# Expert weights of a two-layer decoder step in pieces of 8 KB, with buffers used and released in pairs

## What was changed

Each transfer still brings 2 MB into one buffer, but with two experts in place of four and 8 KB that lie together for each expert and partition in place of 4 KB: four rows of gate or up, two rows of down. Two neighbouring buffers hold the same rows of the four experts of a gang, and TensorE waits for both, works through both and counts them as done once. All counts on `unit_done` are halved. The order of the features over partitions changes with the pieces, in the gather and in the transposes of the hidden values alike. The diff, cut to its core:

```diff
+    PAIRS = UNITS // 2
...
-            return ring_slot(l, n % RING).rearrange("p (j k n) -> p j k n", j=GANG, k=per)
+            return ring_slot(l, n % RING).rearrange("p (j k n) -> p j k n", j=GANG // 2, k=per)
...
-        gate_rows = I["w_gate"].rearrange("l g e (u p k) f -> u p (l g e) (k f)", u=4, p=P)
-        up_rows = I["w_up"].rearrange("l g e (u p k) f -> u p (l g e) (k f)", u=4, p=P)
-        down_rows = I["w_down"].rearrange("l g e (u p) d -> u p (l g e) d", p=P)
+        gate_rows = I["w_gate"].rearrange("l g e (u p k) f -> u p (l g e) (k f)", u=2, p=P)
+        up_rows = I["w_up"].rearrange("l g e (u p k) f -> u p (l g e) (k f)", u=2, p=P)
+        down_rows = I["w_down"].rearrange("l g e (u p k) d -> u p (l g e) (k d)", u=2, p=P)
...
-                    part, e = n % UNITS, bass.ds(gang * GANG + l * NE, GANG)
-                    rows = (gate_rows, up_rows, down_rows)[part // 4][part % 4]
-                    sp.dma_start(ring_slot(l, n % RING).rearrange("p (j n) -> p j n", j=GANG), rows[:, e, :]).then_inc(S(f"ring{n % RING}_in{l}"), 16)
+                    part = n % UNITS
+                    e = bass.ds(gang * GANG + l * NE + part % 2 * (GANG // 2), GANG // 2)
+                    rows = (gate_rows, up_rows, down_rows)[part // 4][part % 4 // 2]
+                    sp.dma_start(ring_slot(l, n % RING).rearrange("p (j n) -> p j n", j=GANG // 2), rows[:, e, :]).then_inc(S(f"ring{n % RING}_in{l}"), 16)
...
-                        sp.wait_ge(S(f"unit_done{l}"), ii * (2 * UNITS) + (n + 1))
+                        sp.wait_ge(S(f"unit_done{l}"), ii * (2 * PAIRS) + (n // 2 + 1))
...
-                            last = mm(ps[:, k // 4, (k % 4) * P:(k % 4 + 1) * P], pairs_of_x(t)[:, k // 2, :, k % 2],
+                            last = mm(ps[:, k // 4, (k % 4) * P:(k % 4 + 1) * P], rows_of_x(t)[:, k // 4, :, k % 4],
...
-                def unit(n, turn, x, banks):
+                def pair(n, turn, x, banks):
...
-                    w = ring_weights(l, n, 2 if part < 8 else 1)
-                    ks = [2 * (part % 4), 2 * (part % 4) + 1] if part < 8 else [part - 8]
-                    pe.wait_ge(S(f"ring{r}_in{l}"), turn * (16 * 2 * UNITS // RING) + 16 * (n // RING + 1))
-                    for i, k in enumerate(ks):
+                    per = KC // 2 if part < 8 else 2
+                    w = [ring_weights(l, n + half, per) for half in range(2)]
+                    u = part % 4 // 2
+                    for half in range(2):
+                        pe.wait_ge(S(f"ring{r + half}_in{l}"), turn * (16 * 2 * UNITS // RING) + 16 * (n // RING + 1))
+                    for k in range(per):
                         for c, bank in enumerate(banks):
                             for j in range(GANG):
-                                last = mm(ps[j * CAP:(j + 1) * CAP, bank, :], x[:, k, j * CAP:(j + 1) * CAP],
-                                          w[:, j, i, c * HALF:(c + 1) * HALF], start=(part % 4 == 0 and i == 0),
-                                          stop=(part % 4 == 3 and i == len(ks) - 1))
+                                last = mm(ps[j * CAP:(j + 1) * CAP, bank, :], x[:, u * per + k, j * CAP:(j + 1) * CAP],
+                                          w[j // 2][:, j % 2, k, c * HALF:(c + 1) * HALF], start=(u == 0 and k == 0),
+                                          stop=(u == 1 and k == per - 1))
                     last.then_inc(S(f"unit_done{l}"), 1)
...
-                            for u in range(4):
-                                unit(odd * UNITS + u, turn, XG, [2])
+                            for u in (0, 2):
+                                pair(odd * UNITS + u, turn, XG, [2])
```

More of the change, by code:

```diff
@@ L398, in ring_done @@
                 def ring_done(r):
-                    sp.wait_ge(S(f"unit_done{l - 1}"), rm1 * (GANGS * UNITS) + (GANGS * UNITS - RING + r + 1))
+                    sp.wait_ge(S(f"unit_done{l - 1}"), rm1 * (GANGS * PAIRS) + (GANGS * PAIRS - RING // 2 + r // 2 + 1))
                 for n in sorted(range(start, start + SLOTS), key=lambda n: ring_order(l, n)):
@@ L473, in _ @@
                     for n in range(2 * UNITS):
-                        sp.wait_ge(S(f"unit_done{l}"), ii * (2 * UNITS) + (n + 1))
+                        sp.wait_ge(S(f"unit_done{l}"), ii * (2 * PAIRS) + (n // 2 + 1))
                         load_unit(n + RING, (ii * 2 + (n + RING) // UNITS) % GANGS)
                 for n in range(2 * UNITS - RING):
-                    sp.wait_ge(S(f"unit_done{l}"), rm1 * (GANGS * UNITS) + ((GANGS - 2) * UNITS + n + 1))
+                    sp.wait_ge(S(f"unit_done{l}"), rm1 * (GANGS * PAIRS) + ((GANGS - 2) * PAIRS + n // 2 + 1))
                     load_unit(n + RING, GANGS - 2 + (n + RING) // UNITS)
@@ L923, in scatter, with rows_of_x @@
                         last.then_inc(S(f"scat{l}"), 1)
-                def pairs_of_x(t):
-                    return X[0:ROWS[t], t, :].rearrange("t (u p k) -> t u p k", u=KC // 2, k=2)
+                def rows_of_x(t):
+                    return X[0:ROWS[t], t, :].rearrange("t (u p k) -> t u p k", u=2, k=KC // 2)
                 def gather(it):
@@ L968, in moe @@
                             pe.wait_ge(S(f"ht{l}"), it + 1)
-                            for u in range(4):
-                                unit(odd * UNITS + u, turn, XG, [2])
+                            for u in (0, 2):
+                                pair(odd * UNITS + u, turn, XG, [2])
                             gather(it + 1)
                             pe.wait_ge(S(f"h_ready{l}"), it + 1)
-                            for u in range(4):
-                                unit(odd * UNITS + 4 + u, turn, XG, [3])
+                            for u in (0, 2):
+                                pair(odd * UNITS + 4 + u, turn, XG, [3])
                             pe.wait_ge(S(f"y_sb{l}"), it + 1)
@@ L980, in moe @@
                             for f in range(DE // P):
-                                last = tr(ps[:, 2, f * P:(f + 1) * P], HS[:, f * P:(f + 1) * P], ident)
+                                last = tr(ps[:, 2, f * P:(f + 1) * P], HS.rearrange("c (u p k) -> c u p k", u=2, k=2)[:, f // 2, :, f % 2], ident)
                             last.then_inc(S(f"ht_ps{l}"), 1)
@@ L990, in moe @@
                             pe.wait_ge(S(f"ht{l}"), it + 2)
-                            for u in range(4):
-                                unit(odd * UNITS + 8 + u, turn, HT, [4, 5])
+                            for u in (0, 2):
+                                pair(odd * UNITS + 8 + u, turn, HT, [4, 5])
                 pe.wait_ge(S(f"y_sb{l}"), rm1 * GANGS + (GANGS + 1))
@@ L1208, in moe @@
                         it = rd * GANGS + p
-                        act.wait_ge(S(f"unit_done{l}"), it * UNITS + 4)
+                        act.wait_ge(S(f"unit_done{l}"), it * PAIRS + 2)
                         act.wait_ge(S(f"h_ready{l}"), it + 1)
                         fn(SG, ps[:, 2, :], ACT.Silu).then_inc(S(f"sg{l}"), 1)
-                        act.wait_ge(S(f"unit_done{l}"), it * UNITS + 8)
+                        act.wait_ge(S(f"unit_done{l}"), it * PAIRS + 4)
                         move_gathered(it + 1)
@@ L1217, in moe @@
                         fn(PWT, ps[:, 6, 0:NT], ACT.Copy).then_inc(S(f"pwt_sb{l}"), 1)
-                        act.wait_ge(S(f"unit_done{l}"), it * UNITS + 12)
+                        act.wait_ge(S(f"unit_done{l}"), it * PAIRS + 6)
                         fn(Y, ps[:, 4:6, :].rearrange("p j n -> p (j n)"), ACT.Copy).then_inc(S(f"y_sb{l}"), 1)
@@ L1542, in moe @@
                         dve.wait_ge(S(f"sg{l}"), it + 1)
-                        dve.wait_ge(S(f"unit_done{l}"), it * UNITS + 8)
+                        dve.wait_ge(S(f"unit_done{l}"), it * PAIRS + 4)
                         tt(HS, SG, ps[:, 3, :], ALU.mult).then_inc(S(f"h_ready{l}"), 1)
```

## What the kernel has to compute

```python
for gi in range(N_GROUPS):
    hid = (jax.nn.silu(jnp.einsum('nd,edf->nef', xt, w_gate[gi]))
           * jnp.einsum('nd,edf->nef', xt, w_up[gi]))
    out = out + jnp.einsum('nef,efd->nd', hid * combine[:, gi, :, None], w_down[gi])
```

## Baseline

| | |
|---|---|
| time, median of 3 | 1882.28 us |
| the profiled execution, its own time | 1885.03 us |
| its span | 1883.3 us |
| TensorE matmul busy | 1482.2 us, 79% |
| VectorE busy | 413.3 us, 22% |
| ScalarE busy | 259.8 us, 14% |
| granted TensorE clock, mean | 0.899 of full speed |
| moved by DMA | 535.17 MB, mean 284 GB/s |
| HBM read | 521.75 MB |
| chain that ended last | PE 49%, DMA 35%, SyncE's queue 8%, VectorE 4%, ScalarE 3% |

### Profiler output for the unedited kernel

One profiled execution on the slowest core, in us unless ns is written; L12 is line 12 of the kernel. 1 busy time (PEld: TensorE's weight loads), 2 busy tenths in 40 slices (PEclk: granted clock), 3 DMA queues, 4 the chain that ended last, 5 costly groups with the idle time before them and its releaser, 6 DMA issues.

```text
span 1883.3 us, 21663 instructions
## 1 busy us (share of the span) xinstructions
PE 1482.2 (79%) x9042; PEld 783.4 (42%) x9042; DVE 413.3 (22%) x954; ACT 259.8 (14%) x502; POOL 116.0 (6%) x266
## 2 busy tenths in 40 slices
PE   8999998789765776667599998996988767666763
PEld 6675566445321222122375554574453222222220
DVE  1135234141101110111411342332321111011104
ACT  2222112110000000000122211122000000000001
POOL 5112100000000000000020111000000000000000
PEclk9999999777988989899799978997867899989997
DMA  8335645665999999999633435464739999999993
GB/s 285 135 116 169 185 179 180 243 248 212 409 409 410 410 409 410 409 410 409 248 113 111 137 119 186 143 236 152 317 143 409 409 409 410 410 410 409 410 410 142
DMA packets 167249, 535.17 MB, mean 284 GB/s; under 512 B 5582, under 2 KB 23054, under 8 KB 167184
## 3 DMA queue, kind: packets, MB, share of 16 engines
q1 hardware_dynamic: 163296, 522.08, 72.0%
q0 software_dynamic: 2160, 5.89, 1.1%
q10 hardware_dynamic: 1728, 6.29, 1.0%
HBM read 521.75 MB, written 12.49 MB: 284 GB/s over the span
## 4 chain that ended last, share of the span: by engine, by line
PE 49%; DMA 35%; SPq 8%; DVE 4%; ACT 3%; issue 1%; DVEq 0%; ACTq 0%; POOL 0%
PE ps L636 12%; DMA scr<-in_w_up 9%; SPq L438 8%; DMA MEMB<-in_w_gate 8%; DMA scr<-in_w_gate 7%; PE ps L691 6%; PE ps L670 6%; DMA W<-in_w_up 5%; PE ps L954 5%; PE ps L934 3%; DMA W<-in_w_down 3%; PE ps L651 2%; PE ps L784 2%; DMA W<-in_w_gate 1%; PE ps L803 1%
## 5 line engine op out<-in xcount | busy, mean ns | idle before, releaser
L954 PE MATMUL ps<-W,scr 128*32 128x512 f32 x1536 | 211.7, 685 | 126.5 <-DMA W<-in_w_gate 69.6
L636 PE MATMUL ps<-XT,W 128*128 128x288 f32 x896 | 227.9, 417 | 3.5 <-ACT XT L1044 2.2
L636 PEld LDWEIGHTS ps<-XT,W 128*128 128x128 f32 x896 | 174.2, 196 | 53.9 <-ACT XT L1044 3.0
L934 PE MATMUL ps<-scr,X 128*128 128x128 f32 (+1 forms) x864 | 177.4, 341 | 0.0
L1544 DVE TENSOR_TENSOR scr<-scr,ps 128x512 f32<-128x512 f32 x16 | 11.0, 688 | 750.4 <-PE ps L954 750.4
L954 PE MATMUL ps<-scr 128*32 128x512 f32 x768 | 99.0, 641 | 84.9 <-DMA scr<-in_w_gate 30.5
L954 PEld LDWEIGHTS ps<-W,scr 128*32 128x32 f32 x1536 | 46.5, 120 | 276.1 <-DMA W<-in_w_gate 104.9
L934 PEld LDWEIGHTS ps<-scr,X 128*128 128x128 f32 (+1 forms) x864 | 136.7, 214 | 51.4 <-issue 24.3
L954 PE MATMUL ps<-MEMB,scr 128*32 128x512 f32 x768 | 107.3, 702 | 30.0 <-DMA MEMB<-in_w_gate 30.0
L670 PE MATMUL ps<-W,MEMB 128*128 128x512 f32 x256 | 116.4, 609 | 0.8 <-ACT MEMB L1071 0.8
L954 PEld LDWEIGHTS ps<-scr 128*32 128x32 f32 x768 | 21.8, 113 | 161.3 <-DMA scr<-in_w_gate 46.3
(11 more groups left out here) (286 smaller groups left out, 1368.8 us busy)
## 6 DMA issues: line engine op xcount, KB each, us to landing
W<-in_w_gate SPq DMA_DIRECT2D x32, 2048.0 KB, 23.8
W<-in_w_up SPq DMA_DIRECT2D x32, 2048.0 KB, 23.7
W<-in_w_down SPq DMA_DIRECT2D x32, 2048.0 KB, 23.9
scr<-in_w_gate SPq DMA_DIRECT2D x16, 2048.0 KB, 23.7
MEMB<-in_w_up SPq DMA_DIRECT2D x16, 2048.0 KB, 23.8
scr<-in_w_down SPq DMA_DIRECT2D x16, 2048.0 KB, 23.7
MEMB<-in_w_gate SPq DMA_DIRECT2D x16, 2048.0 KB, 23.6
scr<-in_w_up SPq DMA_DIRECT2D x16, 2048.0 KB, 24.1
```

Of the source, the lines that this page charges most:

```text
L636: last = mm(bank[:, 0:NT], w[:, k, c * P:(c + 1) * P], XT[:, k, :], start=(k == 0), stop=(k == KC - 1))
L934: last = mm(ps[:, k // 4, (k % 4) * P:(k % 4 + 1) * P], pairs_of_x(t)[:, k // 2, :, k % 2], PG[0:ROWS[t], t, :, :].rearrange("p j c -> p ( ...
L954: last = mm(ps[j * CAP:(j + 1) * CAP, bank, :], x[:, k, j * CAP:(j + 1) * CAP], w[:, j, i, c * HALF:(c + 1) * HALF], start=(part % 4 == 0 ...
```

## Timing with the edit

The kernel needs nearly the same time, 0.23% less.

The changed kernel takes 1879.34 us, the median of 14 runs (1876.22 to 1883.31), against 1883.41 us for the kernel before (14 runs): a ratio of 0.9977, with a 95% interval of 0.9969 to 0.9984. That is 4 us faster, where 18 were forecast.

What follows compares the result with a forecast made beforehand. The prediction took DMA transfers to bound the expert stages. Its sum was 1882.3 - 28 (faster transfers) + 8 (pairs) = 1862 us; it forecast 1864 us, range 1856 to 1889.

Steps and rivals of the forecast that it cites:

- The transfers set the pace and would reach 423 GB/s with pieces of 8 KB: Expert stages: DMA engines full at 410 GB/s; 8 KB pieces give about 423, so two layers save 28 us.
- The gather of 8.75 us plus a pair fits in that: Between head and tail of a stage, later releases cost nothing: transfers land 24 us after issue, covering gather plus pair.
- The pairs cost 8 us: Head and tail of each expert stage: pairs release and start later, 2.1 + 2.0 us per layer, 8 us in all.
- The rival named in the forecast: Expert stages: 8 KB carried as two of 4 KB, or memory capped at 410 GB/s: 1890 us; slower given 0.14.

## Looking back

### Why the prediction was wrong in size

The forecast was 1864 us, the time 1879.3. The direction was right and the time lies in the range, but the gain is 4 us and not 18. (The forecast's own sum comes to 1862 us, a gain of 20; it gives no reason for the 2 us between.) A stage here is the time from the first to the last expert matmul of a layer. Point by point:

**The transfers set the pace and would reach 423 GB/s with pieces of 8 KB: right.** They ran at 421 GB/s where they had run at 410, with all DMA engines full both times. The forecast drew a line through the time of a 2 KB and of a 4 KB piece on one DMA engine; at 8 KB it gave 310 ns, and 421 GB/s are 311 ns. The line's slope is 75.2 ns for 2 KB, which is 27.2 GB/s for an engine and 436 GB/s for sixteen. The Trainium skill, page "DMA: Bandwidth & Descriptors", section "Where 436 GB/s comes from", gives 435 GB/s as the ceiling of the 16 SBUF ports; the 410 and 421 GB/s of the traces lie below it, and the slope comes to nearly the same. From the first refill to the last landing a stage took 454.3 us before and 442.2 us in the changed kernel with the gather's old step put back: 12.2 us a stage, 24.4 in all, where 28 were forecast.

**"The gather of 8.75 us plus a pair fits in that": this is the step that failed.** A gather collects the tokens of the next four experts while the transfers issued before it keep the DMA busy. The forecast took its length from the kernel before and put this term at nothing. But the diff also changes how the gather reads its weight operand: with four weight rows in a partition, the token columns that belong together lie 16 bytes apart and no longer 8. A weight load of 128 columns took 302 ns at the least instead of 187, a gather 15.3 us instead of 8.75, and over the kernel TensorE had 102 us more of gather (279.1 against 177.4). Given to the kernel before by itself, this step made the same 15.3 us gather and cost 8.5 us (1892.0 against 1883.5); taken back alone in the changed kernel, it returned the 8.75 us gather and shortened the two stages by 11 us. It acts at the head of a stage. There the ring gets nothing back during the gather, and the DMA, which had 20 us of work queued, stood empty for 4.5 us of the 24.4 between two refills. Another 1 us comes from the first refill, which leaves later. In the long middle, where the DMA engines stay full at 421 GB/s, the 57 us of added busy time in 390 cost nothing. Nor does the slow gather cost anything at the tail: the chain that ended last runs through TensorE there, which is late for the last buffers, yet from the last landing to the end it took 5.1 to 5.3 us with the wide step and 5.0 to 5.5 with the old one.

The Trainium skill, page "SBUF — State Buffer", section "Door 1: The DMA port swizzle (why `[64,N]` ≈ `[32,N]`)", speaks of lines of 16 bytes in SBUF and says that full bandwidth needs "≥2 hits per line". The trace agrees at the upper clock: steps of 4 and 8 bytes, with four and two floats in a line, load in medians of 189 and 196 ns, a step of 16 bytes, with one, in 303 to 333 ns. At the lower clock the three steps load alike (282 to 334 ns). The same passage puts the free step at 4 fp32; here a step of 4 floats was the slow one, and the measurement decides.

**The pairs cost 8 us: right in kind, too small at the tail.** With the pairs alone in the kernel before, the time went up by 9.7 us (1893.2), and the two profiled stages by 13.5 us. In the changed kernel with the gather's old step they take 10.8 us of the stages. The terms of the sum were 2.1 us at the head and 2.0 at the tail of each stage. At the head the first refill left 5.8 us after the start instead of 3.6 (mean of four stages): 2.2 us, as forecast, though neither of the two times was the 4.2 or 2.1 us of the forecast, since TensorE works there at the lower clock before the change too. At the tail 5.2 us passed from the last landing to the end instead of 2.0: 3.2 us. The forecast had doubled the 1.97 us that the last buffer takes at the full clock. But TensorE idled for the last pair and then did its first matmuls at the lower clock: 4.95 us at a granted clock of 0.73, and in the kernel before with pairs 6.2 us at 0.59, for work that takes 3.6 us at 1.00.

**The sum in the profiled stages.** Both stages together took 2.5 us less than before (917.5, the mean of two traces, against 920.0). The rate gives 24.4 us. The pairs take 10.8 of them, the wide step 11.1. Against the forecast's 20, that is 3.6 from the rate, 2.8 from the pairs and 11.1 from the gather. By the medians of whole runs the wide step costs only 3 to 5 us in the presence of the pairs; why the two measures differ is open.

**The main cause,** then: the gain of the longer pieces is there, some 24 us, and the change gives it back in about equal parts, through weight loads that are 1.7 times slower for a 16-byte step of the gather's operand (196 to 328 ns) and leave the DMA queue empty at each stage's head, and through pairs that refill the ring later and finish it later, each time at TensorE's lower clock.

**The rival named in the forecast, that 8 KB pieces would run as two of 4 KB (1890 us), did not happen:** 118097 packets moved the bytes that 167249 had moved.

### What to carry to other kernels

A change of layout has two ends: when weights are packed in longer runs for the DMA, the index that the runs take over shows up as a wider step in the operand that must match them, and its cost is to be looked up there too, in every instruction whose access pattern the diff alters, before any duration of the old kernel is reused. When the bottleneck is a stream that a ring feeds, look at the first refills and at the last landing: slack in the middle says nothing about them. An engine that ends the chain need not be what a change costs; compare the time from the last landing to the end in both kernels. Work placed behind a wait, at a head or a tail, is to be priced at the clock that the rows show there, not at the mean.

### What the runs showed of the hardware

- By the rates of full stretches (387, 410 and 421 GB/s on 16 engines) a piece of 2, 4 and 8 KB takes 84.7, 159.8 and 311 ns on one DMA engine. The first two give 9.5 ns for each piece and 75.2 ns for each 2 KB, and the third fits. Pieces of 8 KB brought 421 GB/s to one core.
- In a gather of 48 matmuls a float32 weight load of 128 columns from SBUF took 189, 196 and 328 ns in the median for steps of 4, 8 and 16 bytes. At a granted clock of 1.00 these are 181 to 192, 187 to 198 and 303 to 333 ns; at 0.50 all three lie between 282 and 334. In groups of four transposes the steps of 4 and 8 bytes took 141 and 201 ns.
- The slow loads are followed by a lower clock, though TensorE isn't idle for a moment: the second gather of the first stage ran at a mean granted clock of 1.00 with the 8-byte step and at 0.69 with the 16-byte step. This is that gather before, and then after:

```profile
449.60:458.30 8.70, 8.70 (x52) 6.77 (x53) 0.00 (x0) 1.88 (x2) 0.00 (x0) 1.00 1.02 411
```

```profile
451.40:466.60 15.20, 15.20 (x52) 12.24 (x52) 0.00 (x0) 1.88 (x2) 0.00 (x0) 0.69 1.01 424
```

  Busy all the time and still slowed: a busy share of 100% is no sign of the upper clock. The first expert matmuls behind such a gather pay too: 64 of them took 9.15 us instead of 7.05.
- With pairs, and with the 8-byte gather, the clock in the first stage fell as well, from 0.92 to 0.81, and in the second from 0.91 to 0.89, although the same matmuls ran; only their grouping had changed, into longer bursts and longer waits. Why one stage lost more than the other is open.
